# Hybrid convolution encoder on 8 cores: one tile turned by TensorE, Toeplitz blocks built in four places, head convolutions and the last norm's power moved

## The edit

The second tile is scaled as before but turned by 32 transposes on TensorE, evacuated with its modulation by VectorE; its load moves ahead of the taps. The blocks are built in four places (the two ring buffers, `ga`, `V`). The start is reordered: the first halves of a1 of tile 0, then tile 1, then the second halves; a1 of tile 1 moves into the first regular period. All eight head convolutions go to the odd tile (slots 14 to 31; in the first macro tile 20 to 34), with their first block loads after slot 5; two more empty steps stand in each head queue, and steps that need a temporary wait until two are free. The short convolution of an odd tile's row half moves from slots 9 to 15 of that tile to slots 0 to 6 of the next; its edge copies are merged into one set. The power of the final norm is issued after another group, two slots before its multiplication.

```diff
@@ -326,6 +326,18 @@
                 T.op("vector", lambda e: e.tensor_scalar(out=hT[:, kc, :], in0=hT[:, kc, :], scalar1=gsT[:, kc, s:s + 1],
                                                          scalar2=shT[:, kc, s:s + 1], op0=ALU.mult, op1=ALU.add), reads=r, writes=w)
 
+        def turn_tile(i):
+
+            hT, s = hTb[i % 2], mac_seq[i // 2]
+            for kc in range(8):
+                pb, pkey = PB.next()
+                pt = pb[:].bitcast(BF16)
+                for sub in range(4):
+                    pe_transpose(xs[:, sub, kc * 128:(kc + 1) * 128], ("xs", sub), 128, pt, pkey, sub * 128, sub == 3)
+                T.op("vector", lambda e, pt=pt, kc=kc: e.tensor_scalar(out=hT[:, kc, :], in0=pt[:, 0:NT], scalar1=gsT[:, kc, s:s + 1],
+                                                                       scalar2=shT[:, kc, s:s + 1], op0=ALU.mult, op1=ALU.add),
+                     reads=[pkey, "gsT", "shT"], writes=[("hT", i % 2, kc)])
+
         def mod_load(kc, third, pin=False):
             xbuf, xkey = XB.next(pin=pin)
             T.dma("sync", lambda e: e.dma_start(out=xbuf[:, 0:D], in_=wada_d[kc * 128:(kc + 1) * 128, third * D:(third + 1) * D]),
@@ -397,8 +409,8 @@
 
         wtap = gb[:].rearrange("p j r n -> p (j r n)").bitcast(F32)[:, 0:32 * SH * PH]
         gbkeys = [("gb", j, q) for j in range(4) for q in range(2)]
-        T.dma("sync", lambda e: e.dma_start(out=wtap, in_=wt_d), reads=[("w_in", 5, 1)], writes=gbkeys, semkey=("ld", "wtap"))
-        a_load(1, after=[("w_in", 4, 0)])
+        a_load(1, after=[("w_in", 5, 1)])
+        T.dma("sync", lambda e: e.dma_start(out=wtap, in_=wt_d), writes=gbkeys, semkey=("ld", "wtap"))
 
 
@@ -450,12 +462,17 @@
 
 
 
+        NWC = 4 * SH * 128
+        wc_stage = [(w[:], [("wc", n)]) for n, w in enumerate(WC.bufs)]
+        wc_stage.append((ga[:].rearrange("p j r n -> p (j r n)")[:, 0:NWC], [("ga", j, q) for j in range(4) for q in range(2)]))
+        wc_stage.append((V[:].rearrange("p g c -> p (g c)")[:, 0:NWC], [("V", j) for j in range(4)] + ["Vl", "Vr"]))
+
         def wc_build(h, eng):
-            w, wkey = WC.next()
+            w, keys = wc_stage[h % 4]
             T.op(eng, lambda e: e.tensor_tensor(
-                out=w[:].rearrange("p (a c) -> p a c", c=16), in0=wtap[:, h * 160:(h + 1) * 160].unsqueeze(2).to_broadcast([128, 160, 16]),
-                in1=mask[:].unsqueeze(1).to_broadcast([128, 160, 16]), op=ALU.mult), reads=gbkeys + ["mask"], writes=[wkey])
-            T.dma("sync", lambda e: e.dma_start(out=wc_d[h], in_=w[:]), reads=[wkey], writes=[("wcd", h)], semkey=("wcs", h))
+                out=w.rearrange("p (a c) -> p a c", c=16), in0=wtap[:, h * 160:(h + 1) * 160].unsqueeze(2).to_broadcast([128, 160, 16]),
+                in1=mask[:].unsqueeze(1).to_broadcast([128, 160, 16]), op=ALU.mult), reads=gbkeys + ["mask"], writes=keys)
+            T.dma("sync", lambda e: e.dma_start(out=wc_d[h], in_=w), reads=keys, writes=[("wcd", h)], semkey=("wcs", h))
 
         wc_slot = {}
...
@@ -645,6 +662,9 @@
 
         lnq = []
 
+        def spare(ring):
+            return len(ring.bufs) - len(ring.pinned)
+
         def tick():
...
@@ -666,34 +686,40 @@
                         start=(k == 0), stop=(k == SH - 1)),
                         reads=[wkey, ("V", j), "Vl", "Vr"], writes=[bkey], signal=(g == 3 and k == SH - 1))
             WC.unpin(wkey)
-            o, okey = TP.next(pin=True)
+            ob = []
             ls, lskey = LS.next(pin=True)
             if h % 2 == 0:
-                pend["xn"] = XN.next(pin=True)
-            xn, xnkey = pend["xn"]
+                pend["xn"] = []
+            xb_ = pend["xn"]
...
                 return ls[:, k, :].unsqueeze(2).to_broadcast([128, PH, 64])
 
             def evac():
+                if spare(TP) < 2:
+                    return False
+                ob.extend(TP.next(pin=True))
+                o4 = ob[0].rearrange("p (r g c) -> p r g c", r=PH, g=4)
...
@@ -701,13 +727,18 @@
                 SQ.unpin(sqb[1])
 
             def scale():
+                if h % 2 == 0:
+                    if spare(XN) < 1:
+                        return False
+                    xb_.extend(XN.next(pin=True))
+                xn, xnkey = xb_
                 T.op("gpsimd", lambda e: e.tensor_scalar(out=ls[:, 1, :], in0=ls[:, 2, :], scalar1=LN_EPS, scalar2=0.0, op0=ALU.add, op1=ALU.add),
                      reads=[lskey], writes=[lskey])
                 T.op("gpsimd", lambda e: e.tensor_tensor(out=ls[:, 3, :], in0=ls[:, 1, :], in1=mhalf[:], op=ALU.pow),
                      reads=[lskey, "mhalf"], writes=[lskey])
-                T.op("gpsimd", lambda e: e.tensor_tensor(out=xn[:, :, (h % 2) * 64:(h % 2) * 64 + 64], in0=o3, in1=bc(3), op=ALU.mult),
-                     reads=[okey, lskey], writes=[(xnkey, h % 2)] + ([xnkey] if h % 2 == 0 else []))
-                TP.unpin(okey)
+                T.op("gpsimd", lambda e: e.tensor_tensor(out=xn[:, :, (h % 2) * 64:(h % 2) * 64 + 64], in0=o3(), in1=bc(3), op=ALU.mult),
+                     reads=[ob[1], lskey], writes=[(xnkey, h % 2)] + ([xnkey] if h % 2 == 0 else []))
+                TP.unpin(ob[1])
                 LS.unpin(lskey)
 
...
@@ -719,6 +750,7 @@
                         return False
                     got.extend(BR.next(pin=True))
                     br, brkey = got
+                    xn, xnkey = xb_
                     T.dma("sync", lambda e: e.dma_start_transpose(out=br[:], in_=xn[:].rearrange("p r c -> p (r c)")),
                           reads=[xnkey, (xnkey, 0), (xnkey, 1)], writes=[brkey], semkey=("yt", brkey[1]))
...
-                        if (m, q, j) not in zdone:
+                        if (m, q, j) not in zdone or spare(TP) < 2:
                             return False
                         br, brkey = got
                         tts[q] = TP.next(pin=True)
@@ -754,7 +786,7 @@
 
                 def skip():
                     return None
-                steps += [turn, skip, swish(0), gated(0), swish(1), gated(1)]
+                steps += [skip, turn, skip, skip, swish(0), gated(0), swish(1), gated(1)]
             lnq.append(steps)
 
...
-            acc, akey = TP.next(pin=True)
-            tr = [("t1", j, q), ("t1h0", j) if q == 0 else "t1h1", "caT"]
+            box = []
+            tr = [("t1", j, q), "t1h0" if q == 0 else "t1h1", "caT"]
             tv = t1[:, j, q].rearrange("p r n -> p (r n)")
 
             def tap0():
+                if spare(TP) < 2:
+                    return False
+                box.extend(TP.next(pin=True))
+                acc, akey = box
                 T.op(eng, lambda e: e.tensor_scalar(out=acc, in0=tv[:, 0:NT], scalar1=caT[:, j * KA:j * KA + 1], scalar2=None, op0=ALU.mult),
                      reads=tr, writes=[akey])
 
             def tap(k):
+                acc, akey = box
                 T.op(eng, lambda e, k=k: e.scalar_tensor_tensor(out=acc, in0=tv[:, k * 128:k * 128 + NT],
                                                                      scalar=caT[:, j * KA + k:j * KA + k + 1],
                                                                      in1=acc, op0=ALU.mult, op1=ALU.add),
                      reads=tr + [akey], writes=[akey])
 
             def gate():
+                acc, akey = box
                 gv, gkey = gated_rows(0, m, q, j)
                 T.op(eng, lambda e: e.tensor_tensor(out=gv, in0=acc, in1=gv, op=ALU.mult),
                      reads=[akey, gkey], writes=[gkey])
@@ -848,10 +887,16 @@
                      reads=[xkey, "xeps"], writes=[jkey, ("ssE", c)])
                 fin.append((xbuf, xkey, m, r, c))
 
-        def d_finish():
+        fin2 = []
+
+        def d_pow():
             xbuf, xkey, m, r, c = fin.pop(0)
             T.op("gpsimd", lambda e: e.tensor_tensor(out=rsE[:, c:c + 1], in0=ssE[:, c:c + 1], in1=mhalf[:, 0:1], op=ALU.pow),
                  reads=[("ssE", c), "mhalf"], writes=[("rsE", c)])
+            fin2.append((xbuf, xkey, m, r, c))
+
+        def d_finish():
+            xbuf, xkey, m, r, c = fin2.pop(0)
             T.op("vector", lambda e: e.scalar_tensor_tensor(out=xbuf[:, 0:D], in0=xbuf[:, 0:D], scalar=rsE[:, c:c + 1], in1=fg_bc[:],
                                                             op0=ALU.mult, op1=ALU.mult),
                  reads=[xkey, ("rsE", c), "fg_bc"], writes=[xkey])
@@ -876,12 +921,12 @@
             if 1 <= n < 5:
                 xbuf, xkey, c = a_bufs[n - 1]
                 a_scale(xbuf, xkey, xs[:, n - 1, 0:D], ("xs", n - 1), c)
-            if 2 <= n < 6 and i != 2:
+            if 2 <= n < 6 and i > 2:
                 xbar(i, n - 2)
 
-        CONV_ODD = (25, 27, 29, 31, 33, 35)
-        CONV_EVEN = (1, 3)
-        LAST = (9, 11, 13, 15, 33, 35, 25, 27)
+        CONV = (14, 17, 20, 23, 25, 27, 29, 31)
+        CONV_0 = (20, 22, 24, 26, 28, 30, 32, 34)
+        LAST = (9, 11, 13, 15, 33, 35, 25, 26)
 
         def period(i, ev, lo=0):
```

(172 more changed lines are left out.)

## The program it belongs to

```python
def mixer_layer(x, c, norm_g, w_ada, b_ada, w_in, conv_a_w, conv_b_w, conv_b_b, ln_g, ln_b, w_out):
    mod = jax.nn.silu(c) @ w_ada + b_ada                      # (B, 3D), D = 1024
    shift, scale, gate = jnp.split(mod, 3, axis=-1)
    h = rmsnorm(x, norm_g) * (1.0 + scale[:, None, :]) + shift[:, None, :]
    p = h @ w_in                                              # (B, L, 3584)
    a_in, a_b, a_c, a_z, b_v, b_g, b_z = jnp.split(p, SPLITS, axis=-1)   # 512 each
    # group A: short gated convolution, 3 taps
    y_a = a_b * dwconv(a_c * a_in, conv_a_w) * jax.nn.silu(a_z)
    # group B: GLU -> depthwise convolution of 31 taps -> layer norm in each of 8 heads of 64 channels -> swish
    u = b_v * jax.nn.sigmoid(b_g)
    u = dwconv(u, conv_b_w) + conv_b_b
    y_b = jax.nn.silu(head_layernorm(u, ln_g, ln_b)) * jax.nn.silu(b_z)
    y = jnp.concatenate([y_a, y_b], axis=-1) @ w_out
    return x + gate[:, None, :] * y
# after the layer: a final RMSNorm with final_g
```

## The kernel as it stood

| | before |
|---|---|
| median of 3 runs | 2366.51 us |
| the profiled execution: its own time; span of its slowest core | 2372.01 us; 2370.4 us |
| spans of the eight cores | 2342.6 to 2370.4 us |
| mean granted TensorE clock, all cores | 0.975 to 0.978 of full |
| busy: TensorE, VectorE, ScalarE, GpSimd | 2194.2, 1350.5, 1045.0, 1047.2 us |
| TensorE busy in 0-60, 60-100, 100-140 us | 35.05, 19.33, 19.34 us |
| DMA share of 16 engines there | 0.98, 1.19, 0.93 |
| an odd tile's stretch, 1136-1204: TensorE, VectorE, GpSimd busy | 65.52, 46.21, 35.18 of 68 us |
| an even tile's stretch, 1204-1272 | 67.64, 35.83, 27.57 of 68 us |
| 380-2240 us: TensorE busy | 1805.58 of 1860 us |
| 2260-2300 us: TensorE, VectorE busy | 35.35, 36.20 of 40 us |
| 2300-2340 us: TensorE busy | 35.11 of 40 us |
| norm of one head on GpSimd: power, scaling | 1718, 1058 ns |

### One profiled run, no edit

How to read it: one execution, slowest core, us unless ns; L and a number is a source line. 1 busy time by engine, 2 the same in 40 slices (tenths; PEclk the granted TensorE clock), 3 DMA queues, 4 the chain that set the end, 5 groups by cost and what they waited for, 6 DMA issues and landing times.

```text
span 2370.4 us, 41124 instructions; the slowest of 8 cores (2342.6 to 2370.4 us)
## 1 busy us (share of the span) xinstructions
PE 2194.2 (93%) x11857; PEld 1070.0 (45%) x12084; DVE 1350.5 (57%) x1960; ACT 1045.0 (44%) x1680; POOL 1047.2 (44%) x1282
## 2 busy tenths in 40 slices
PE   5389899999999999999999899999999899999994
PEld 1144444454544545454444445444454444445441
DVE  1135556564655666575556657555665665566594
ACT  2224535455353545435444543544454354545322
POOL 4133435263543536354453535445353443635265
PEclk9789999999999999999999999999999999999997
DMA  9958467565655666574556756456575655656344
GB/s 241 197 141 235 122 165 189 174 187 146 204 136 156 172 174 191 152 211 145 159 162 165 189 155 215 140 157 164 165 201 157 190 151 143 177 165 198 118 134 160
DMA packets 379657, 403.27 MB, mean 170 GB/s; under 512 B 282968, under 2 KB 308608, under 8 KB 379440
## 3 DMA queue, kind: packets, MB, share of 16 engines
q1 hardware_dynamic: 369936, 391.18, 58.3%
q0 software_dynamic: 9504, 9.44, 2.7%
HBM read 271.37 MB, written 89.33 MB: 152 GB/s over the span
## 4 chain that ended last, share of the span: by engine, by line
PE 72%; issue 7%; DMA 7%; POOL 6%; DVE 5%; SPq 2%; ACT 1%; DVEq 0%; POOLq 0%; ACTq 0%
PE pb L517 53%; PE pb L832 13%; PE pb L664 4%; DMA wc<-wc_scratch 4%; POOL xb L841 3%; SPq L316 1%; DVE tp L839 1%; DMA xb<-w_ada 1%; POOL rsE L853 1%; DMA hT<-xs 1%; DVE tp L800 1%; POOL t L782 1%; DVE t L533 1%; PE pb L511 0%; DVE ls L688 0%
## 5 line engine op out<-in xcount | busy, mean ns | idle before, releaser
L517 PE MATMUL pb<-hT,w_in_sb 128*128 128x512 bf16 x6973 | 1571.5, 382 | 48.8 <-ACT tp L525 23.4
L517 PEld LDWEIGHTS pb<-hT,w_in_sb 128*128 128x128 bf16 x7168 | 698.8, 98 | 868.9 <-issue 64.8
L841 POOL TENSOR_TENSOR xb<-tp,xb 128x512 f32<-128x512 f32 x256 | 338.0, 1331 | 346.5 <-DVE tp L839 343.2
L847 ACT ACTIVATE tp<-xb 128x1025 bf16<-128x1025 f32 x128 | 136.0, 1062 | 581.1 <-POOL xb L841 570.0
L525 ACT ACTIVATE tp<-pb 128x512 f32<-128x512 f32 (+1 forms) x392 | 227.4, 581 | 295.4 <-PE pb L517 262.7
L855 DVE SCALAR_TENSOR_TENSOR xb<-xb,rsE,fg_bc 128x1024 f32<-128x1024 f32 x128 | 164.2, 1283 | 252.4 <-POOL rsE L853 252.4
L832 PE MATMUL pb<-w_out_sb,gb 128*128 128x512 bf16 x977 | 255.2, 381 | 8.3 <-DVE gb L748 7.5
L832 PE MATMUL pb<-w_out_sb,ga 128*128 128x512 bf16 x976 | 254.5, 381 | 0.8
L296 POOL TENSOR_TENSOR rsA<-ssA,mhalf 128x1 f32<-128x1 f32 (+1 forms) x130 | 82.7, 636 | 335.8 <-ACT xs L294 235.1
L706 POOL TENSOR_TENSOR ls<-ls,mhalf 128x8 f32<-128x8 f32 x128 | 219.9, 1718 | 19.0
L664 PE MATMUL pb<-wc,V 128*128 128x128 bf16 x2560 | 169.7, 224 | 53.6 <-DMA wc<-wc_scratch 36.4
(11 more groups left out here) (84 smaller groups left out, 1447.0 us busy)
## 6 DMA issues: line engine op xcount, KB each, us to landing
xb<-x SPq DMA_DIRECT2D x256, 512.0 KB, 6.8
wc<-wc_scratch SPq DMA_DIRECT2D x128, 640.0 KB, 6.2
y<-xb SPq DMA_DIRECT2D x128, 512.0 KB, 3.3
u_scratch<-u_sb SPq DMA_DIRECT2D x128, 128.0 KB, 2.0
V<-u_scratch SPq DMA_DIRECT2D x64, 256.0 KB, 4.0
xb<-w_ada SPq DMA_DIRECT2D x24, 512.0 KB, 8.3
w_in_sb<-w_in POOLq DMA_DIRECT2D x14, 512.0 KB, 45.4
wc_scratch<-wc SPq DMA_DIRECT2D x8, 640.0 KB, 6.6
```

Source lines behind the costliest of these rows:

```text
L517: T.op("tensor", lambda e, bank=bank, kc=kc: e.matmul(bank[:, 0:n], lhsT=w_in_sb[:, kc, col0:col0 + 128], rhs=hT[:, kc, 0:n], start=(kc == ...
L841: T.op("gpsimd", lambda e: e.tensor_tensor(out=xbuf[:, h * NT:(h + 1) * NT], in0=tmp[:], in1=xbuf[:, h * NT:(h + 1) * NT], op=ALU.add), re ...
L847: T.op("scalar", lambda e: e.activation(out=TPT[jkey[1]][:].bitcast(BF16)[:, 0:D + 1], in_=xbuf[:], func=AF.Square, scale=1.0 / 32, accum_ ...
```

## Timing with the edit

Change in run time: -2.4%.

The changed kernel takes 2311.23 us (median of 4 runs, 2309.74 to 2315.67), against 2368.77 us for the kernel before in the same comparison (median of 4, the three runs of the table before and one more): ratio 0.9762, 95% interval 0.9739 to 0.9785. Some executions of a kernel run at a lower granted clock and take longer; the ratios compare the fast ones alone, while the medians further down can include slow ones, so a ratio is not always the quotient of two medians. Its profiled execution took 2309.74 us, with a span of 2308.2 us on its slowest core (2282.0 to 2308.2 us over the eight); the granted clock is 0.983 to 0.989 where it was 0.975 to 0.978.

What follows compares the result with a forecast made beforehand. The prediction took TensorE, busy for 93% of the span, to bound the kernel, so only its idle time could be won. Its sum was 2366 - 25 - 15 - 13 = 2313 us, range 2288 to 2343.

Steps and rivals of the forecast that it cites:

- The start: Kernel start: 20 us of TensorE's 23.4 us wait on DMA transposes and the 5.9 us gb wait go, about 25 us.
- The steady stretch: Convolution's 27.7 us of waits for Toeplitz blocks: loads 2 to 4 get more lead, saving 15 us.
- The end: Last twelve rows: later power lets TensorE set the pace, saving some 18 us, less about 5: 13 us.
- the power's wait for ScalarE's square: Last rows: GpSimd's power waits for the square between two 1.27 us additions, so a row takes 5.27 us.
- The way to slower: Output projection: GpSimd backlog delays 15 odd tiles 4 us each, start gives only 10 us; about 2385 us; slower 0.07.
- 5 us of costs: Last tile: short convolutions moved later, on VectorE busy 36 of 40 us, give back about 5 us.
- the three terms: Savings at the start (25 us), in the steady stretch (15 us) and at the end (13 us).

## Looking back

### Why the time was forecast rightly and two of its terms were not

The forecast was 2313 us; 2311.23 us was measured. The main cause of the gain is the place of GpSimd's power of the final norm: with the later power alone the kernel before took 2312.84 us (ratio 0.9790, about 50 us less), and with the power put back the changed kernel took 2339.29 us instead of some 2306 us on that chip's scale. The second cause is the second tile turned by TensorE: alone 0.9919, about 19 us. Together they gave 0.9717, about 67 us, where the whole change gave 0.9762. The other parts of the change brought nothing in sum and probably cost about 11 us: the intervals of these two ratios overlap, but TensorE's waits in 340-2190 us agree, 6.5 to 12.6 us over the cores with the two parts alone and 15.6 to 27.3 us with the whole change.

- **The start, forecast as 25 us.** The forecast took 20 us for the DMA transposes and 5.9 us for an earlier end of the first macro tile's convolutions. The mechanism was right: in the kernel before, four transposes were in flight from 67 to 112 us beside the weight loads, and TensorE waited 23.4 us. The wait was put down to ScalarE's evacuation `tp`, because the modulation of the turned tile stood in ScalarE's order before the evacuations of the first tile's matmuls. The turn alone moved the first output projection of an even tile from 267 to 247 us; the whole new start brought it to 238 us, so by the chain the term measured 29 us. The wait of 5.8 us for `gb` stayed with the turn alone and left with the whole change, as forecast.
- **The steady stretch, forecast as 15 us from a longer lead of the block loads: the step that failed.** It gave 24 us by the chain, but not for that reason. Head convolutions and loads put back in their old slots left the ratio where it was (0.9752 against 0.9762). The longer lead kept and the power put back took the waits for the blocks from 12.7 to 28.4 us over the cores down to 0.0 to 12.2 us, but TensorE then waited elsewhere, 33.9 to 40.2 us in all where it had been 29.8 to 47.4, and the ratio was 0.9908, no better than the turn alone (0.9919). The later power alone, with every load in its old slot, took all of TensorE's waits there down to 4.9 to 12.5 us and a macro tile from 137.8 to 134.5 us, 46 us in 14. The forecast gave the power nothing in this stretch, and read a wait for a DMA as a matter of that DMA's own lead. What stood behind it was VectorE, which waited 208.3 us there for the power, and 51.1 us with the later power alone. The head convolutions and the short convolution in their new places then gave back part of the gain: a macro tile of the whole change takes 136.1 us.

  That VectorE's wait ended in TensorE's waits is shown by the run with the power alone. By which way is shown in part. With the power back in the changed kernel TensorE waited 14.9 to 17.8 us at the projections for banks that VectorE's gate product frees, and with the later power not at all. In the kernel before no such wait stands, and the way may have gone through the queue that issues the loads. That queue issues loads and stores in the order of the program: around 1020 us of the kernel before, on one core, a store of finished rows held it from 1015.52 us, and the next block load followed at 1021.28 us, 0.15 us behind it. SyncE waited for VectorE's final multiplication, which these stores need:

```profile
SPq L65 <- DVE xb L855: 650.5, 108, 19.0
```

  With the later power this was still 596.7 us, so the sum does not decide it, and for the kernel before the way stays open.
- **The end, forecast as 13 us from 18 less 5.** It gave 9 us by the chain in the whole change and 12 us by the later power alone (174 to 162 us). The forecast blamed the power's wait for ScalarE's square. The rows of VectorE and GpSimd show another loop: power, final multiplication, gate product of the next row, additions, power, 5.27 us in all, in which the additions waited 2.26 us for VectorE and the power followed them without a gap. Moving the power broke this loop too, so the sign was right. The forecast then put GpSimd's two additions and its power at 3.2 us a row, so that TensorE would set the pace at 3.4 us. They take 3.5 and 0.54 us back to back, GpSimd sets the pace at 3.99 us, and TensorE ends its matmuls 18 us before the span ends. The additions became slower (2.50 to 3.5 us the pair), and so did VectorE's multiplication (1.28 to 2.17 us), since both engines now work at the same time. The later short convolutions show as a wait of 8.7 us for `gb` at the last output projections; the run without that move at the end was not made.
- **The way to slower, a backlog where the head norms fall on the output projection,** was given 2385 us. Something like it was there, hidden under the larger gain. With both the head and the short convolutions of the steady stretch back in their old places the ratio was 0.9676 and TensorE's waits in that stretch 4.7 to 11.8 us, against 15.6 to 27.3 us in the changed kernel. With the short convolution alone put back into the odd tile, beside the head convolutions in their new slots, the kernel took 2408.29 us, ratio 1.0075, with 56.2 to 77.7 us of such waits and a granted clock of 0.949 to 0.972 by core, on a chip where the kernel with both moves back had 0.972 to 0.986. So the short convolution had to leave the odd tile once the head convolutions had moved, and the pair of moves together bought nothing.

That the time was met is in good part luck. By the runs the sum is about 19 us for the turn and 50 us for the power, less some 11 us for the rest; the forecast had 25 us for the start, 18 us for the power (at the end alone), 15 us for a longer lead that brought nothing and 5 us of costs. The power's effect in the steady stretch, which was not in the sum, stood in for the lead and paid for the costs, which the forecast named as a way to slower and left out of its sum. By the chain, of one core of one execution each, the three terms come to 29, 24 and 9 us, 62 us in all against the 53 forecast.

### What to carry to other kernels

When an in-order engine idles in front of an instruction that waits for a cheap one on another engine, look up what stands behind it in its queue: here the place of a power of 0.55 us was worth 50 us, although VectorE was busy for only 57% of the span. A wait for a load is not always cured by an earlier load: with the earlier loads alone the waits for them fell and TensorE waited as long in other places. So compare the sum of an engine's waits over all cores, and not one row of one core. And test the parts of a composite change alone: two of them gave all of the gain, and two others gave none together, since one of them only made room for the other.

### What the runs showed of the hardware

VectorE and GpSimd slowed each other down where both worked from SBUF. VectorE's final multiplication (both inputs in SBUF) takes 1.28 us beside an idle GpSimd and 2.15 to 2.18 us beside its additions in the last rows; GpSimd's pair of additions takes 2.50 us and then 3.48 to 3.50 us. At the start of the kernel before, the building of a block took 2.81 us on VectorE alone and 4.53 us on GpSimd alone. With both begun at the same time (56.09 and 56.11 us) GpSimd's took 4.54 us and VectorE's 7.20 us, nearly the sum of the two. The Trainium skill, page "SBUF — State Buffer", section "SBUF: two separate sides", says that a VectorE operation with two SBUF inputs and a GpSimd operation that reads SBUF contend for one shared port pair, and that one fully blocks the other. The trace agrees: in that pair GpSimd's building, the earlier by 0.02 us, took as long as alone and VectorE's took 4.39 us more.

Four DMA transposes of 128 x 1024 elements, issued while the DMA engines were full (share 1.20 of 16 engines in 67-112 us), occupied SyncE's queue for 33.1 us in the kernel before, and four of the same size at 191.9 us (share 0.87 in 180-220 us) for 10.4 us:

```profile
67.19 33.09 SPq L316 DMA_TRANSPOSE hT<-xs  x4
...
191.91 10.38 SPq L316 DMA_TRANSPOSE hT<-xs  x4
```

The turn on TensorE in the same place of the changed kernel took 1.95 us for 32 transposes, and their evacuation by VectorE 3.71 us.
